# Gate unit ahead of the GLU units, value and gate in one strip, and 32x32 turns on VectorE in a two-layer encoder trunk

## What was changed

- The order of the units in the second layer is gc, four units `vg`, gc, out1, out1. A unit `vg` is 2048 columns of the GLU: each strip of 512 holds 256 columns of value and the 256 of gate that belong to them. VectorE multiplies the value in PSUM by the norm's factor and the sigmoid in one instruction; ScalarE's copy of the value is gone. The convolution goes in four parts instead of two.
- The turns of ya, yb, h, the GLU and gate c leave TensorE, and the copies out of PSUM behind them ScalarE or VectorE. VectorE turns each 128x512 tile in squares of 32x32 straight into place, and the rows of the weights are put in the matching order. Where a scale went with the copy (pool scale, norm gain), it is an instruction of its own. The turns of q, the probabilities and d stay.
- The sums over channels for the layer norm took 32 matmuls each. VectorE adds over the blocks first, and 4 and 2 matmuls are left.
- The holding cores do 53 multiplications, not 55.

```diff
-HOLD = 55
+HOLD = 53
...
-         "val": (2, 32), "gate": (2, 32), "gc": (2, 32), "out1": (2, 32)}
-STAGES = (("q", 0), ("ga", 0), ("gb", 0), ("u", 0), ("out0", 0), ("out0", 1), ("val", 0), ("gate", 0),
-          ("val", 1), ("gate", 1), ("gc", 0), ("gc", 1), ("out1", 0), ("out1", 1))
+         "vg": (4, 32), "gc": (2, 32), "out1": (2, 32)}
+STAGES = (("q", 0), ("ga", 0), ("gb", 0), ("u", 0), ("out0", 0), ("out0", 1), ("gc", 0),
+          ("vg", 0), ("vg", 1), ("vg", 2), ("vg", 3), ("gc", 1), ("out1", 0), ("out1", 1))
...
-                        for kb in range(KB):
-                            mm = nc.tensor.matmul(ps[:, bank, 0:NEW], ones[:, :], src[:, kb, :],
-                                                  start=kb == 0, stop=kb == KB - 1)
+                        for i, src in enumerate(parts):
+                            mm = nc.tensor.matmul(ps[:, bank, 0:NEW], ones[:, :], src, start=i == 0,
+                                                  stop=i == len(parts) - 1)
...
-                    20: [turn(7, ya[:, 0, :], ya_turned, (ya_ready, 1))],
-                    22: [turn(6, ya[:, 1, :], ya_turned, (ya_ready, 2))],
-                    24: [turn(7, ya[:, 2, :], ya_turned, (ya_ready, 3), (yaT_ready, 1))]})
+                    12: [scores(5)], 15: [probs_turn(5)], 17: [weighted_values(5)]})
...
-                unit("val", 0, 0, h1, every, free=((h_ready, 3),), ready={0: (h1T_ready, 3), 16: (h1T_ready, 6)}, hooks={
-                    3: [turn(7, h[:, 0, 1, :], h_turned, (h_ready, 4), (h1T_ready, 2))],
...
-                unit("gc", 1, 3, h1, every[1:], free=((sig_done, 6),), hooks={
-                    3: [turn(7, sgc[:, 0, :], c_turned, (gate_c, 1), (uT_ready, 5))],
-                    4: [turn(6, sgc[:, 1, :], c_turned, (gate_c, 2), (uT_ready, 6))],
-                    9: [channel_sums(y, 7, ln_mean_mm, (conv_done, 2), (cT_ready, 1))],
-                    16: [channel_sums(sqc, 6, ln_var_mm, (ln_squared, 1), (cT_ready, 2))]})
+                unit("gc", 0, 0, h1, every[1:], free=((h_ready, 3),), ready={0: (h1T_ready, 3), 16: (h1T_ready, 6)},
+                     hooks={16: [hidden_sums]})
+                unit("vg", 0, 3, h1, every, free=((h_ready, 6),))
+                unit("vg", 1, 0, h1, every, free=((gate_c, 2),))
+                unit("vg", 2, 3, h1, every, free=((u_ready, 3),))
+                unit("vg", 3, 0, h1, every, free=((u_ready, 6),))
+                unit("gc", 1, 3, h1, every[1:], free=((u_ready, 9),), hooks={
+                    19: [token_sums([part[:, i, :] for i in range(4)], 7, ln_mean_mm, (parts_added, 4))],
+                    23: [token_sums([part[:, i, :] for i in range(2)], 6, ln_var_mm, (squares_added, 2),
+                                    (rms1_out, 1))]})
...
+                def group(x, k0, g, n=16):
+
+                    return x[:, k0:k0 + n, TG * g:TG * g + TG]
+
+                def turned(dst, src):
+
+                    return nc.vector.transpose(dst, src.rearrange("p (b c) -> p b c", c=TG))
...
+                def hidden_t(n):
+                    i = 0
+                    for g in range(GROUPS):
+                        dve.wait_ge(h_ready, GROUPS * n + g + 1)
+                        i = after(turned(group(h1T, 16 * n, g), h[:, g, n, :]))
+                    for g in range(GROUPS):
+                        dve.wait_ge(dve_step, i - GROUPS + 1 + g)
+                        nc.vector.tensor_tensor(group(h1T, 16 * n, g), group(h1T, 16 * n, g),
+                                                blocks("g1", 16 * n, 16, TG), ALU.mult).then_inc(h1T_ready, 1)
...
+                def glu(i):
+
+                    bank = 3 - 3 * (i % 2)
                     for g in range(GROUPS):
-                        dve.wait_ge(val_out, GROUPS * n + g + 1)
-                        dve.wait_ge(sig_done, GROUPS * n + g + 1)
-                        nc.vector.tensor_tensor(sg[:, g, :], vv[:, g, :], sg[:, g, :], ALU.mult).then_inc(u_ready, 1)
...
+                        dve.wait_ge(sig_done, GROUPS * i + g + 1)
+                        nc.vector.scalar_tensor_tensor(sg[:, g, :], ps[:, bank + g, 0:STRIP // 2], root1[:, 2, g:g + 1],
+                                                       sg[:, g, :], ALU.mult, ALU.mult).then_inc(u_ready, 1)
+                    if i:
+                        dve.wait_ge(conv_done, i)
+                    for g in range(GROUPS):
+                        dve.wait_ge(u_ready, GROUPS * i + g + 1)
+                        turned(group(uT, 0, g, 8), sg[:, g, :]).then_inc(uT_ready, 1)
...
+                    yn = y[:, 8 * i:8 * i + 8, :]
+                    nc.vector.tensor_tensor(yn, yn, blocks("dwb", 8 * i, 8, NEW), ALU.add).then_inc(conv_done, 1)
+                    dve.wait_ge(conv_done, i + 1)
+                    nc.vector.tensor_reduce(part[:, i, :], by_token(yn), AX.X, ALU.add).then_inc(parts_added, 1)
...
+                gate_t(0)
+                for i in range(4):
+                    glu(i)
+                    convolve(i)
...
+    turn = np.arange(D).reshape(2, STRIPS, KB // 2, TG).swapaxes(1, 2).reshape(D)
+
+
+    glu = w_c[:, 0:2 * D].reshape(D, 2, 2, STRIPS, 2, STRIP // 2).transpose(0, 2, 4, 3, 1, 5).reshape(D, 2 * D)
```

More of the change, by code:

```diff
@@ L162, in build @@
         prod = work(2 * NEW * TAPS, 4 * 2 * STRIP).rearrange("p (k t s) -> p k t s", k=2, t=NEW)
-        vv = work(GROUPS * STRIP).rearrange("p (g c) -> p g c", g=GROUPS)
-        sg = work(GROUPS * STRIP).rearrange("p (g c) -> p g c", g=GROUPS)
+        sg = work(GROUPS * STRIP // 2).rearrange("p (g c) -> p g c", g=GROUPS)
         junk = work(STRIP)
-        o = work(4 * STRIP, 4 * 2 * STRIP + 2 * NEW * TAPS).rearrange("p (n g c) -> p n g c", n=2, g=2)
+        o = work(4 * STRIP, 4 * 2 * STRIP).rearrange("p (n g c) -> p n g c", n=2, g=2)
         attn = carver(sb("attn", [P, 13696]), 13696)
@@ L183, in build @@
         yb = attn(GROUPS * STRIP).rearrange("p (g c) -> p g c", g=GROUPS)
-        uT = attn(2 * KB // 2 * OWN, 0).rearrange("p (n k t) -> p n k t", n=2, k=KB // 2)
-        y = attn(KB * NEW).rearrange("p (k t) -> p k t", k=KB)
+        uT = attn(8 * OWN, 0).rearrange("p (k t) -> p k t", k=8)
+        y = attn(KB * NEW, KB * OWN).rearrange("p (k t) -> p k t", k=KB)
         sqc = attn(KB * NEW).rearrange("p (k t) -> p k t", k=KB)
@@ L188, in build @@
         ycT = attn(KB * NEW).rearrange("p (k t) -> p k t", k=KB)
+        part = attn(4 * NEW).rearrange("p (i t) -> p i t", i=4)
         ps = ctx.enter_context(nc.psum_tensor("ps", [P, 8, STRIP], F32))
@@ L239, in build @@
         ya_ready = sem("ya_ready")
-        ya_turned = sem("ya_turned")
         yaT_ready = sem("yaT_ready")
@@ L245, in build @@
         yb_ready = sem("yb_ready")
-        yb_turned = sem("yb_turned")
         ybT_ready = sem("ybT_ready")
@@ L249, in build @@
         h_squared = sem("h_squared")
-        h_turned = sem("h_turned")
         h1T_ready = sem("h1T_ready")
@@ L254, in build @@
         rstd1_ready = sem("rstd1_ready")
-        val_out = sem("glu_value_ready")
         sig_done = sem("glu_sigmoid_ready")
         u_ready = sem("glu_ready")
-        u_turned = sem("glu_turned")
         uT_ready = sem("glu_t_ready")
@@ L261, in build @@
         ln_mean_mm = sem("ln_mean_summed")
+        parts_added = sem("ln_parts_added")
         centred = sem("ln_centred")
+        squares_added = sem("ln_squares_added")
         ln_squared = sem("ln_squared")
@@ L267, in build @@
         gate_c = sem("gate_c_ready")
-        c_turned = sem("gate_c_turned")
         cT_ready = sem("gate_c_t_ready")
@@ L464, in hidden_sums @@
                     pe.wait_ge(h_squared, 2 * GROUPS)
-                    pe.wait_ge(h1T_ready, 5)
                     for n in range(2):
@@ L468, in hidden_sums, with token_sums @@
                     mm.then_inc(rms1_mm, 1)
-                def channel_sums(src, bank, done, *waits):
+                def token_sums(parts, bank, done, *waits):
                     def task():
@@ L502, in _ @@
                      ready={0: (yaT_ready, 3), 16: (ybT_ready, 3)}, hooks={
-                    2: [turn(6, d[:, 0, :], d_turned, (d_copied, 1), (yaT_ready, 2))],
+                    2: [turn(6, d[:, 0, :], d_turned, (d_copied, 1))],
                     3: [turn(7, d[:, 1, :], d_turned, (d_copied, 2))],
                     5: [turn(6, d[:, 2, :], d_turned, (d_copied, 3), (dT_ready, 1))],
-                    8: [pool_products],
-                    10: [turn(7, yb[:, 0, :], yb_turned, (yb_ready, 1))],
@@ L508, in _ @@
[L508 to L513, removed]
+                    8: [pool_products]})
@@ L515, in h1 @@
+                unit("out0", 1, 3, lambda kb, s, g: yT[:, kb, TG * g:TG * g + TG], every, free=((yb_ready, 3),))
                 def h1(kb, s, g):
                     return h1T[:, kb, TG * g:TG * g + TG]
-                unit("val", 0, 0, h1, every, free=((h_ready, 3),), ready={0: (h1T_ready, 3), 16: (h1T_ready, 6)}, hooks={
```

(150 more changed lines are left out.)

1 line of the change is left out of this document (removed).

## The computation

```python
for layer in range(2):
    hn = rms_norm(h, norm_g[layer])
    if layer == 0:                                   # D = 4096, float32 throughout
        q, k, v, gate_a, u_b, gate_b = split(hn @ w_in_ab)
        y_a = window_attention(q, k, v, rel_bias, sinks) * silu(gate_a)      # 2048 wide
        y_b = multiscale_pool(u_b, w_pool, pool_scale) * silu(gate_b)        # 2048 wide
        h = h + concat(y_a, y_b) @ w_out_ab                                  # 4096 x 4096
    else:
        val, glu_gate, gate_c = split(hn @ w_in_c, 3)                        # 4096 x 12288
        u = val * sigmoid(glu_gate)
        y = causal_depthwise_conv(u, width 31) + dw_b
        y = silu(layer_norm(y) * ln_g + ln_b)
        h = h + (y * silu(gate_c)) @ w_out_c                                 # 4096 x 4096
return rms_norm(h, final_norm_g)
```

## The kernel as it stood

| what | value |
|---|---|
| device time, median of 3 | 1260.21 us (1258.83 to 1261.4) |
| profiled execution, its own time | 1260.04 us |
| its span (core 0, the slowest) | 1258.2 us |
| other computing cores | 1256.8 us each |
| the four holding cores | 1210.5 to 1210.8 us |
| PE busy | 1184.2 us (94%) |
| PEld, DVE, ACT busy | 403.7, 280.3, 83.2 us |
| moved by DMA | 494.19 MB, mean 393 GB/s |
| chain that ended last | PE 82%, DMA 17%, ACT 1% |
| TensorE waiting for weights | 63.6 us in 45 waits |

### Its profile

How to read it: one execution, slowest core, us unless ns; L and a number is a source line. 1 busy time by engine, 2 the same in 40 slices (tenths; PEclk the granted TensorE clock), 3 DMA queues, 4 the chain that set the end, 5 groups by cost and what they waited for, 6 DMA issues and landing times.

```text
span 1258.2 us, 22841 instructions; the slowest of 8 cores (1210.5 to 1258.2 us)
## 1 busy us (share of the span) xinstructions
PE 1184.2 (94%) x10998; PEld 403.7 (32%) x10998; DVE 280.3 (22%) x269; ACT 83.2 (7%) x164; POOL 11.6 (1%) x10
## 2 busy tenths in 40 slices
PE   6999999999999999999999999999999789977875
PEld 2455534334333333333333333333333125221211
DVE  3320064443000010000100000597005962100000
ACT  1000011121000000000100000000001001100000
POOL 0012000000000000000000000000000000000000
PEclk9999999999999999999999999999999999999999
DMA  8998799988999999999999999999999999999996
GB/s 363 430 427 338 283 360 353 351 326 343 377 388 418 408 425 397 406 384 409 400 388 401 407 411 405 390 403 401 415 409 420 427 427 428 426 429 427 428 426 259
DMA packets 36093, 494.19 MB, mean 393 GB/s; under 512 B 4128, under 2 KB 4256, under 8 KB 5920
## 3 DMA queue, kind: packets, MB, share of 16 engines
q1 hardware_dynamic: 34848, 486.29, 94.7%
q10 hardware_dynamic: 1152, 6.43, 1.2%
HBM read 491.66 MB, written 1.05 MB: 392 GB/s over the span
## 4 chain that ended last, share of the span: by engine, by line
PE 82%; DMA 17%; ACT 1%; SPq 0%; issue 0%; DVE 0%; ACTq 0%
PE ps L344 72%; DMA raw<-w_stream 17%; PE ps L388 2%; PE ps L475 1%; PE ps L405 1%; PE ps L392 1%; PE ps L390 1%; PE ps L458 1%; PE ps L420 0%; PE ps L337 0%; PE ps L372 0%; PE ps L430 0%; PE ps L445 0%; PE ps L446 0%; PE ps L431 0%; ACT attn L831 0%
## 5 line engine op out<-in xcount | busy, mean ns | idle before, releaser
L344 PE MATMUL ps<-raw,own 128*32 128x512 f32 x5632 | 615.7, 593 | 17.0 <-DMA raw<-w_stream 17.0
L344 PEld LDWEIGHTS ps<-raw,own 128*32 128x32 f32 x5632 | 182.8, 110 | 421.5 <-issue 393.4
L344 PE MATMUL ps<-raw,attn 128*32 128x512 f32 x2560 | 283.7, 594 | 34.8 <-DMA raw<-w_stream 34.8
L344 PE MATMUL ps<-raw,work 128*32 128x512 f32 x1536 | 170.4, 602 | 11.9 <-DMA raw<-w_stream 11.9
L344 PEld LDWEIGHTS ps<-raw,attn 128*32 128x32 f32 x2560 | 79.1, 110 | 229.8 <-issue 170.8
L344 PEld LDWEIGHTS ps<-raw,work 128*32 128x32 f32 x1536 | 49.7, 111 | 126.9 <-issue 114.1
L745 DVE TENSOR_TENSOR work<-attn,cols 128x3968 f32<-128x3968 f32 x16 | 68.7, 4292 | 31.3 <-ACT attn L903 30.8
L748 DVE TENSOR_REDUCE attn<-work 128x128 f32<-128x3968 f32 x16 | 68.6, 4286 | 0.5
L736 DVE TENSOR_TENSOR work<-work 128x512 f32<-128x512 f32 x6 | 3.8, 688 | 207.6 <-ACT work L897 207.6
L703 DVE TENSOR_TENSOR attn<-ps,attn 128x512 f32<-128x512 f32 x3 | 1.9, 685 | 153.9 <-PE ps L458 153.9
L784 DVE TENSOR_TENSOR work<-ps,work 128x512 f32<-128x512 f32 x4 | 2.7, 691 | 145.6 <-ACT work L942 145.5
(11 more groups left out here) (116 smaller groups left out, 326.9 us busy)
## 6 DMA issues: line engine op xcount, KB each, us to landing
raw<-w_stream SPq DMA_DIRECT2D x228, 2048.0 KB, 10.0
raw<-w_stream SPq DMA_DIRECT2D x4, 1024.0 KB, 14.8
work<-x_t SPq DMA_DIRECT2D x8, 416.0 KB, 17.1
attn<-bias_in ACTq DMA_DIRECT2D x1, 2496.0 KB, 22.3
work<-rows_in ACTq DMA_DIRECT2D x1, 1536.0 KB, 13.4
cols<-cols_in ACTq DMA_DIRECT2D x1, 1076.0 KB, 11.9
work<-gf_in ACTq DMA_DIRECT2D x1, 512.0 KB, 19.1
out_t<-work SPq DMA_DIRECT2D x2, 256.0 KB, 2.5
```

The lines of the kernel that those rows point to most:

```text
L344: mm = nc.tensor.matmul(ps[TG * s:TG * s + TG, bank + i, :], stationary(j, s, g), raw[:, c % RING, STRIP * s:STRIP * s + STRIP], start=j = ...
```

## Forecast, written ahead of the run

TensorE was taken to bound three-group work and weight arrivals two-group work. From 1260 us, 15 us of waiting (ring lead) and 11 us of turns were subtracted, giving 1234 us, with a range of 1226 to 1246 us.

## On the chip

Change in run time: -1.6%.

The changed kernel takes 1240.08 us (1239.3 to 1241.56); the kernel before, run beside it, 1260.81 us. The ratio is 0.9839, 95% interval 0.9822 to 0.9856: 1.6% faster, 20.7 us. The forecast was 1234 us in a range of 1226 to 1246. All medians here leave out the executions in the slow state, which were two: 1268.42 us with a ring of 8 slots, and 1276.69 us with 8 slots and the gate unit put back.

The account below looks back on a forecast made before the run.

Parts of the forecast that it names:

- What sets the pace: Three-group units: TensorE, 2.58 us a chunk; two-group units: weights, a chunk every 2.45 us against 1.75 us of work.
- Work taken off TensorE: Where TensorE sets the pace (ya, yb, h, first GLU half): fifteen turns of 0.72 us removed, 11 us gained.
- The other seven turns and 14.6 us of sums over channels: Where weights are awaited: removing the other turns, ScalarE's copies and the 64 channel sums gives nothing.
- The lead in the ring: Two-group unit ahead of GLU units spends about six landed chunks, 15 us; 128 three-group chunks behind give it back.
- VectorE's chain: After the last vg unit: some 41 us to the mean, TensorE there after about 33; 7 us wait costs no arrivals.
- The other side: Holding cores stop some 65 us before the end; clock at half makes 26 chunks take 3.5 us: 1261 us; slower 0.03.

## Afterwards

### Why the prediction was right, and one term too large

**The main cause.** Two gains of about the same size: work has left TensorE where TensorE sets the pace, and a gate unit, which needs less of TensorE for each chunk of weights, now stands ahead of the GLU units and uses up landed weights that the GLU units behind it earn back. With the gate unit put back behind the GLU units, and all else as changed, the kernel took 1248.95 us, against 1240.08 us with it in front and 1259.75 us for the kernel before. So the early gate unit is worth 8.9 us (10.5 by the median span of the computing cores) and the other parts 10.8 us (9.9). The order shows in TensorE's waits for weights, 77.1 us with the gate unit put back and 66.1 us with it in front. Against the kernel before, with 63.6 us, they did not fall: work that left a stretch of waits became waiting there.

**What sets the pace, as forecast.** TensorE does where three groups of tokens are worked on (2.58 us a chunk of weights), the weights do where two are (2.45 us a chunk against 1.75 us of work). The prediction had 2.58 us from a piece that it read wrongly: the 1392 products are not 58 chunks of 24 but 56 of 24 and the first three of a two-group unit, of 16; the count is the same by chance, and as every product takes the same time there, the pace stands. Twenty-four extra turns on TensorE among the three-group units made the kernel 17.4 us slower (1257.49 us), and 24 among the two-group units left it at 1239.65 us. The busy shares don't show this: the DMA is busy 0.99 to 1.01 of both stretches. The Trainium skill, Perfetto Trace Analysis, section Identifying the Most-Contended Engine, calls the occupancy of the 16 DMA engines misleading and goes by the use of HBM's bandwidth instead; the traces agree, with 405 to 410 GB/s at TensorE's pace and 427 GB/s where weights are awaited.

**Work taken off TensorE, 11 us forecast.** Fifteen turns of 0.72 us each stood where TensorE sets the pace. The stretch up to the end of out0 became 6.5 us shorter (nine turns, 6.5 us), and the 128 chunks of value and gate 4.8 us (six turns, 4.3 us, and a sum of 0.5 us that moved into the gate unit): 11.3 us, and 10.8 us by the kernel with the gate unit put back. The other seven turns and 14.6 us of sums over channels, 19.6 us in all, lay among waits for weights, and the prediction put them at nothing. They gave next to nothing: the two-group stretch was 304.8 us long before, and 303.1 us with them gone and the gate unit put back.

**The lead in the ring, 15 us forecast: too large.** Weights land ahead of their use in a ring of ten chunks, and the lead is what has landed and is not used up. The mechanism held. A two-group unit in front of three-group work spends landed weights, and the DMA earns them back at 425 to 429 GB/s while TensorE is at full work; at the end of the GLU units a transfer again landed 9.4 us after its issue, as it had before the gate unit (9.6 us). With two slots less in the ring the kernel took 1248.57 us, 8.5 us more, for two spells of spent lead at 2 x 2.45 us each; by the median span of the computing cores it was 9.7 us, and 4.9 us with the gate unit put back, where there is one spell. The step that failed is the size of this term: the prediction let TensorE spend all of the six landed chunks. It can't. Where weights are awaited a transfer lands 20.7 us after its issue and one is issued in 4.9 us, so 8.4 of ten chunks are in flight and 1.6 landed, not none: they are the pair that TensorE is at work on for 3.7 us, for 20.7 + 3.7 us are five transfers of 4.9 us, the whole ring. The lead that can be spent is 6.3 - 1.6 = 4.7 chunks, 11.5 us by this estimate. Measured were 8.0 us in the early unit on the slowest core (70.4 us for 32 chunks, which arrive in 78.4) and 9.1 to 9.4 us on the other three, 8.4 us for all two-group units together (303.1 us with the gate unit put back, 294.7 with it in front), 8.9 us in device time and 10.5 us by the median span. The 1 to 3.5 us between these and the estimate are less than one transfer of two chunks (4.9 us); no run here separates them.

**VectorE's chain, forecast to be harmless.** It was: the sums for the mean were ready 39 us after the last GLU unit, TensorE waited 2.7 us for them (7 us were forecast), and lost nothing by it: the 96 chunks behind the GLU units took 224.3 us, and with the gate unit put back, without that wait, 128 took 303.1, which leaves 224.7 for 96. The page's chain does run over the convolution (VectorE 3%), but the DMA moved 425 GB/s from 1004 to 1060 us, so hardly any arrivals were lost. It is not harmless in any kernel. With the order alone changed on the kernel before, half of the convolution (68.6 us) and not a quarter is left behind the last gate projection, the ring fills, TensorE's clock falls while it waits, and the kernel took 1303.31 us.

**The other side, 1261 us if the clock fell when the holding cores end.** It did not. They end at 1167.5 to 1167.8 us, and the granted clock of the slowest computing core is 1.00 in every stretch up to 1228 us, when the last products are all but through (engines' busy us, then granted clock, the DMA's share and GB/s):

```profile
1166.00:1190.00 24.00, 17.46 (x157) 4.69 (x160) 0.00 (x0) 0.00 (x0) 0.00 (x0) 1.00 1.01 427
1190.00:1210.00 20.00, 15.00 (x136) 3.75 (x128) 0.00 (x0) 0.00 (x0) 0.00 (x0) 1.00 1.01 428
1210.00:1220.00 10.00, 7.49 (x68) 1.88 (x64) 0.00 (x0) 0.00 (x0) 0.00 (x0) 1.00 0.99 419
1220.00:1228.00 8.00, 6.71 (x68) 1.97 (x64) 0.00 (x0) 0.00 (x0) 0.00 (x0) 1.00 0.51 204
```

The forecast is 6 us under the measured time. The lead's term was 15 us where the order gave 8.9, and that is all of it; the others add up as forecast within 1 us.

### What to carry to other kernels

Where one stretch is paced by the engine and another by the loads, put a piece of the second kind in front of, or between, pieces of the first: each such spell spends the lead that the buffers hold, and the engine-bound work behind it earns it back, if there is enough of it (here 128 chunks at 0.13 us each). The Trainium skill, Perfetto Trace Analysis, section Optimization Strategy, advises interleaving regimes with different contended engines; here it gave 8.9 us. Size it by what is landed at the pace of the engine less what is landed when the engine starves, both from the time from issue to landing, and look first at whether the chain of dependent work that the other engines have left behind the engine-bound units still fits into what now follows them. Price work taken off the busiest engine by stretch: the same 24 turns were worth 17.4 us in one and nothing in the other.

### What the runs showed of the hardware

- VectorE turned a tile of 128x512 float32 in squares of 32 in 0.67 us, SBUF to SBUF, and 128x256 in 0.40 us:

```profile
L626 DVE STREAM_TRANSPOSE attn<-work x12: 402/403/436, 758.8 to 1006.6; 128x256 f32<-128x256 f32 x12
L626 DVE STREAM_TRANSPOSE attn<-attn x10: 668/670/712, 308.1 to 1073.2; 128x512 f32<-128x512 f32 x10
```

  The Trainium skill, VectorE: DVE Perf Modes, section The three transpose paths, says that VectorE turns only blocks of 32x32 and each by itself; that is why the rows of the weights had to be put in another order. A plain copy of a turned tile out of PSUM took ScalarE 0.60 us before, so the turn costs little more than the copy that it replaces.
- With the order alone changed, TensorE stood still for 17 us (1078 to 1095 us). Its granted clock was 1.00 until 1080 us and 0.5 from 1085 to 1130 us, though TensorE was busy 30 us of the last 36, and the sums ran 1.9 times as long (13.93 us against 7.29). From 1150 us on it was 1.00 again. The Trainium skill, TensorE: Matmul & The Clock Gate, Part 1, says that the throttled clock is the default and activity lifts it; the trace agrees, with the fall in the standstill and the rise behind it. A wait of 2.7 us in the changed kernel left the clock at 1.00.
- With 8 slots the last transfer of one core came 4 to 8 us late (20.1 and 23.5 us to landing where the others are 15.8), and in the kernel with the order alone changed one took 35.2 us where most take 20.7. Why is open; it reached the end because nothing but the last products stands behind it.
